# Encoder layer: four plain pairs and 18 block jobs in the up stages, token sums by copies and adding transfers

### What is the reference?

```python
def swiglu_ffn(x, w_gate_up, w_down):
    g, u = jnp.split(x @ w_gate_up, 2, axis=-1)
    return (jax.nn.silu(g) * u) @ w_down

r = x + 0.5 * rms_norm(swiglu_ffn(rms_norm(x, norm_ffn1_pre), w_ffn1_gate_up, w_ffn1_down), norm_ffn1_post)
...
r = r + 0.5 * rms_norm(swiglu_ffn(rms_norm(r, norm_ffn2_pre), w_ffn2_gate_up, w_ffn2_down), norm_ffn2_post)
```

### Which lines change?

In each up stage the fifth plain pair becomes an eighteenth block job. With an even number of jobs the buffers of a job are chosen by `side(j)`, so that the last job lies where it lay, and some weight buffers move. The four token sums were VectorE subtractions and additions; now ScalarE copies one operand (three of four with the sign turned) into the place of the sum, and a transfer that GpSimd issues adds the other in memory. The order of work on VectorE and ScalarE before the first job is rearranged.

```diff
-    NCL = 5
+    NCL = 4
     NJ = KF - NCL
+    def side(j):
+        return (NJ - 1 - j) % 2
+    B_ORDER = (1, 0, 2, 3, 4, 5, 6)
...
-            return (odd_blocks if j % 2 else even_blocks)[:, part, first:last, :]
+            return (odd_blocks if side(j) else even_blocks)[:, part, first:last, :]
...
+            def token_adds(n):                                            # GpSimd
+                pool.wait_ge(t_made, 4 * n + 3)
+                nc.gpsimd.dma_start(t_raw[:, 3], x12[:], accum_op=ALU.add).then_inc(t3_added, 16)
+                pool.wait_ge(t_made, 4 * n + 4)
+                nc.gpsimd.dma_start(t_raw[:, 4], t_raw[:, 0], accum_op=ALU.add).then_inc(t4_added, 16)
+                pool.wait_ge(t3_added, 16 * (n + 1))
+                nc.gpsimd.dma_start(t_raw[:, 2], t_raw[:, 3], accum_op=ALU.add).then_inc(t2_added, 16)
+            def last_token_add(n):
+                pool.wait_ge(t2_added, 16 * (n + 1))
+                nc.gpsimd.dma_start(t_raw[:, 6], t_raw[:, 2], accum_op=ALU.add).then_inc(t6_added, 16)
             def weight_sums(n, s):
+                token_adds(n)
                 for j in range(NJ):
                     if j == 1:
+                        last_token_add(n)
                         continue
...
+            def token_copies(n):                                          # ScalarE
+                for i, (dst, block, sign) in enumerate(((6, t_raw[:, 1], 1.0), (4, x12[:], -1.0),
+                                                        (3, t_raw[:, 5], -1.0), (2, t_raw[:, 0], -1.0))):
+                    act.wait_ge(x_scaled, 4 * n + i + 1)
+                    nc.scalar.activation(t_raw[:, dst], block, ACT.Copy, scale=sign).then_inc(t_made, 1)
+                    if dst == 6:
+                        token_hi(n, 1)
...
                 split_hi(c0 + 6), split_hi(c0 + 7)                        # ScalarE, up_stage
+                token_copies(n)
                 token_hi(n, 0)
                 up_gate(s, 4)
-                token_hi(n, 1)
+                block_hi(n, s, 0, 0)
                 up_gate(s, 5)
-                token_hi(n, 2)
-                up_gate(s, 6)
-                split_hi(c0 + 8), split_hi(c0 + 9)
-                token_hi(n, 3)
-                block_hi(n, s, 0, 0)
-                up_gate(s, 7)
-                token_hi(n, 4)
                 block_hi(n, s, 0, 1)
+                up_gate(s, 6)
+                token_hi(n, 2)
                 block_hi(n, s, 0, 2)
+                token_hi(n, 3)
                 block_hi(n, s, 0, 3)
+                token_hi(n, 4)
                 token_hi(n, 5)
-                up_gate(s, 8)
-                up_gate(s, 9)
+                up_gate(s, 7)
                 token_hi(n, 6)
...
             def token_lo(n, b):                                           # VectorE
-                dve.wait_ge(t_hi_made[n], b + 1)
-                dve.wait_ge(t_made[n], 3 if b == 0 else 4)
+                dve.wait_ge(t_hi_made, 7 * n + B_ORDER.index(b) + 1)
+                if b == 0:
+                    dve.wait_ge(t4_added, 16 * (n + 1))
+                if b == 2:
+                    dve.wait_ge(t6_added, 16 * (n + 1))
+                if b == 3:
+                    dve.wait_ge(t2_added, 16 * (n + 1))
...
                     if j > 1:                                             # VectorE, jobs
                         job_c22(n, j - 1)
+                    if not j:
+                        block_lo(n, s, j + 1, 0)
                     first_sums(n, s, j + 1)
-                    if not j:
+                    if j:
+                        block_lo(n, s, j + 1, 0)
+                    else:
                         second_sums(n, s, j + 1)
-                    block_lo(n, s, j + 1, 0)
...
-                scaled_x(n, ci, B11, B12)                                 # VectorE, up_stage
-                token_block(n, 0)
-                scaled_x(n, ci, B22)
+                scaled_x(n, ci, B12, B22, B11)
                 up_pair(s, 4)
-                token_block(n, 1), token_block(n, 2)
-                token_block(n, 3)
                 up_pair(s, 5)
-                token_lo(n, 0), token_lo(n, 1)
+                token_lo(n, 1)
+                first_sums(n, s, 0)                                       # waits for t_made and t3_added
+                token_lo(n, 0)
                 up_pair(s, 6)
-                split_lo(c0 + 8), split_lo(c0 + 9)
-                first_sums(n, s, 0)
-                token_lo(n, 2)
-                up_pair(s, 7)
                 block_lo(n, s, 0, 0)
                 block_lo(n, s, 0, 1)
                 block_lo(n, s, 0, 2)
-                up_scale(s, 8)
-                up_hidden(s, 8)
-                up_scale(s, 9)
+                token_lo(n, 2)
                 token_lo(n, 3)
-                up_hidden(s, 9)
+                up_pair(s, 7)
                 token_lo(n, 4)
                 block_lo(n, s, 0, 3)
                 jobs(n, s)
...
-                    if p == 1 and j < 2:                                  # TensorE, seven
-                        pe.wait_ge(g_scaled if j == 0 else u_scaled, PAIR0[s] + 2 * NCL)
+                    if p == 1 and j == 0:
+                        pe.wait_ge(u_scaled, PAIR0[s] + 2 * NCL - 1)
+                    if p == 7 and j == 0:
+                        pe.wait_ge(u_scaled, PAIR0[s] + 2 * NCL)
```

More of the change, by code:

```diff
@@ L247, in encoder_layer @@
         x12 = at(RAW + SLOTS * KD * P * 4, ("x12", [P, 4, HT], F32))
-        w_up, s24_first = at(WEIGHTS, ("w_up", [P, 3, 2, KD, P], F32R), ("s24_first", [P, 2, BLK], F32))
+        w_up, s24_first = at(WEIGHTS + JOB, ("w_up", [P, 3, 2, KD, P], F32R), ("s24_first", [P, 2, BLK], F32))
         odd_blocks, even_blocks, kept, s24_rest = at(
@@ L251, in encoder_layer @@
             ("kept", [P, 4, HT], F32), ("s24_rest", [P, 2, BLK], F32))
+        w_fourth = at(WEIGHTS + 16 * KIB, ("w_fourth", [P, 2, KD, P], F32R))
         w_up3 = at(WEIGHTS + 2 * JOB, ("w_up3", [P, 2, KD, P], F32R))
@@ L312, in chunk_part @@
             if c == EARLY[-1] + 1:
-                return w_up[:, 2, part]
+                return w_fourth[:, part]
             return w_up3[:, part] if slot_of[c] == 3 else w_up[:, slot_of[c], part]
@@ L341, in u2_kept_at @@
         def u2_kept_at(j):
-            return kept[:, 2 + j % 2, :]
+            return kept[:, 2 + side(j), :]
         def gate_at(j):
-            return (tG, ssq)[j % 2]
+            return (tG, ssq)[side(j)]
         def up_at(j):
-            return (tU, sq)[j % 2]
+            return (tU, sq)[side(j)]
         def chain_bank(j):
-            return bank[:, j % 2, 0:HT]
+            return bank[:, side(j), 0:HT]
         def second_bank(j):
-            return bank[:, 2 + j % 2, 0:HT]
+            return bank[:, 2 + side(j), 0:HT]
         p2_bank = misc[:, 3, 0:HT]
@@ L437, in encoder_layer @@
         h_made = sem("h_made")
-        x_scaled, t_made = [sem("x_scaled1"), sem("x_scaled2")], [sem("t_made1"), sem("t_made2")]
-        t_hi_made, t_lo_made = [sem("t_hi_made1"), sem("t_hi_made2")], [sem("t_lo_made1"), sem("t_lo_made2")]
+        x_scaled, t_made, t_hi_made, t_lo_made = sem("x_scaled"), sem("t_made"), sem("t_hi_made"), sem("t_lo_made")
+        t2_added, t3_added, t4_added, t6_added = (sem(f"t{b}_added") for b in (2, 3, 4, 6))
         s31_made, s24_made = [sem("s31_made1"), sem("s31_made2")], [sem("s24_made1"), sem("s24_made2")]
@@ L864, in split_hi @@
                     act.wait_ge(unit_done, U0["out"] + 2 * KD - 1)
-                elif c - EARLY[0] in (4, 5, 7):
+                elif c - EARLY[0] in (4, 5, 6, 7):
                     act.wait_ge(unit_done, U0["up2"])
                 elif b is not None:
-                    semaphore, value, per = used(c - 3 if c - EARLY[0] == 6 else b)
+                    semaphore, value, per = used(b)
                     act.wait_ge(semaphore, i * per + value)
@@ L909, in up_gate @@
                 nc.scalar.activation(tG[:, p % 2, :], tG[:, p % 2, :], ACT.Silu).then_inc(gate_act, 1)
+            def token_copies(n):
[5 more added lines that the diff above has]
+                        token_hi(n, 1)
             def token_hi(n, b):
-                act.wait_ge(*((x_scaled[n], 2), (x_scaled[n], 1), (t_made[n], 3), (t_made[n], 2), (t_made[n], 1),
-                              (x_scaled[n], 4), (t_made[n], 4))[b])
-                nc.scalar.activation(t_hi[:, b], t_raw[:, b], ACT.Copy).then_inc(t_hi_made[n], 1)
+                act.wait_ge(*((x_scaled, 4 * n + 4), (x_scaled, 4 * n + 1), (t2_added, 16 * (n + 1)), (t3_added, 16 * (n + 1)),
+                              (t4_added, 16 * (n + 1)), (x_scaled, 4 * n + 3), (t6_added, 16 * (n + 1)))[b])
+                nc.scalar.activation(t_hi[:, b], t_raw[:, b], ACT.Copy).then_inc(t_hi_made, 1)
             def block_hi(n, s, j, m):
@@ L1150, in up_stage @@
                 split_hi(c0 + 6), split_hi(c0 + 7)
+                token_copies(n)
                 token_hi(n, 0)
```

(29 more changed lines are left out.)

### What did one profiled run look like?

How to read it: one execution, slowest core, us unless ns; L and a number is a source line. 1 busy time by engine, 2 the same in 40 slices (tenths; PEclk the granted TensorE clock), 3 DMA queues, 4 the chain that set the end, 5 groups by cost and what they waited for, 6 DMA issues and landing times.

```text
span 1022.3 us, 19883 instructions
## 1 busy us (share of the span) xinstructions
PE 1009.0 (99%) x7923; PEld 990.8 (97%) x7923; DVE 811.6 (79%) x1168; ACT 547.1 (54%) x963; POOL 255.3 (25%) x208
## 2 busy tenths in 40 slices
PE   8999999999999999999999999999999999999997
PEld 7999999999999999999999999999999999999997
DVE  6889877876997789678695898986877699769843
ACT  6455555554645564434555555455555553556664
POOL 4112443341010162000323201344353101015221
PEclk9999999999999999999999999999999999999999
DMA  8313343334972051322234121443343696206102
GB/s 236 105 42 111 97 125 83 112 95 125 248 185 62 2 124 56 90 74 60 66 83 124 42 83 42 125 114 93 89 119 83 158 246 154 63 19 173 39 1 88
DMA packets 199595, 103.21 MB, mean 101 GB/s; under 512 B 12296, under 2 KB 197840, under 8 KB 199504
## 3 DMA queue, kind: packets, MB, share of 16 engines
q1 hardware_dynamic: 199392, 101.82, 37.1%
q10 hardware_dynamic: 112, 0.14, 0.1%
HBM read 99.53 MB, written 2.50 MB: 100 GB/s over the span
## 4 chain that ended last, share of the span: by engine, by line
PE 87%; DVE 7%; DMA 2%; issue 1%; ACT 1%; SPq 1%; POOL 0%; POOLq 0%; DVEq 0%; ACTq 0%
PE bank L2320 9%; PE bank L2323 9%; PE bank L2322 9%; PE bank L2181 7%; PE bank L2183 7%; PE bank L2182 7%; PE bank L2230 5%; PE misc L2371 5%; PE misc L2370 5%; PE misc L2369 5%; PE bank L2369 3%; PE bank L2370 3%; PE bank L2371 3%; PE bank L2254 2%; PE misc L2432 2%; PE misc L2320 1%
## 5 line engine op out<-in xcount | busy, mean ns | idle before, releaser
L793 POOL TENSOR_TENSOR ssq<-ssq,sq 128x272 f32<-128x272 f32 x99 | 91.6, 926 | 195.1 <-ACT sq L875 187.7
L2320 PE MATMUL bank<-t_hi,even_blocks 128*128 128x272 f32 x432 | 125.3, 290 | 0.6 <-ACT kept L952 0.6
L2323 PE MATMUL bank<-t_hi,even_blocks 128*128 128x272 f32 x432 | 125.0, 289 | 0.0
L2322 PE MATMUL bank<-t_lo,even_blocks 128*128 128x272 f32 x432 | 124.4, 288 | 0.0
L815 POOL TENSOR_TENSOR s_rest<-s,raw_up 128x512 f32<-128x512 f32 x30 | 66.2, 2206 | 205.9 <-DVE s L1544 205.9
L2320 PE MATMUL bank<-t_hi,odd_blocks 128*128 128x272 f32 x384 | 111.5, 290 | 0.1
L2323 PE MATMUL bank<-t_hi,odd_blocks 128*128 128x272 f32 x384 | 111.1, 289 | 0.0
L2322 PE MATMUL bank<-t_lo,odd_blocks 128*128 128x272 f32 x384 | 110.5, 288 | 0.0
L2182 PE MATMUL bank<-x_lo,w_split 128*128 128x272 f32 x320 | 92.0, 288 | 0.0
L2320 PEld LDWEIGHTS bank<-t_hi,even_blocks 128*128 128x128 f32 x432 | 81.3, 188 | 1.0 <-issue 1.0
L2322 PEld LDWEIGHTS bank<-t_lo,even_blocks 128*128 128x128 f32 x432 | 81.4, 188 | 0.0
(11 more groups left out here) (372 smaller groups left out, 3381.5 us busy)
## 6 DMA issues: line engine op xcount, KB each, us to landing
raw_up<-w_ffn_gate_up SPq DMA_DIRECT2D x88, 512.0 KB, 5.1
quad<-w_ffn_down SPq DMA_DIRECT2D x48, 512.0 KB, 7.1
raw<-w_in SPq DMA_DIRECT2D x14, 512.0 KB, 4.4
raw<-w_ple_gate SPq DMA_DIRECT2D x8, 512.0 KB, 3.6
odd_raw<-w_ffn_down SPq DMA_DIRECT2D x6, 384.0 KB, 4.3
raw<-w_in SPq DMA_DIRECT2D x8, 256.0 KB, 4.4
raw<-w_out SPq DMA_DIRECT2D x16, 128.0 KB, 3.3
raw<-w_out SPq DMA_DIRECT2D x8, 256.0 KB, 4.3
```

The costliest lines, as they stand in the source:

```text
L793: nc.gpsimd.tensor_tensor(dst, dst, sq[:, s % 2, :], ALU.add).then_inc(summed, 1)
L2320: nc.tensor.matmul(out, hi[:, k, :], x_h, start=(k == 0 and p in (1, 2, 7)), stop=False, skip_group_check=True)
L2322: nc.tensor.matmul(out, hi[:, k, :], x_l, start=False, stop=False, skip_group_check=True)
L2323: mm = nc.tensor.matmul(out, lo[:, k, :], x_h, start=False, stop=(k == 3), skip_group_check=True)
```

### How long did it take before?

| | before |
|---|---|
| median of 3 runs | 1024.27 us (1024.2 to 1024.81) |
| the profiled execution: time, span | 1024.12 us, 1022.3 us |
| TensorE matmul busy | 1009.0 us (99%), 7923 instructions |
| VectorE busy | 811.6 us (79%), 1168 instructions |
| ScalarE busy | 547.1 us (54%), 963 instructions |
| GpSimd busy | 255.3 us (25%), 208 instructions |
| granted clock of TensorE, mean | 0.998 |
| chain that ended last | PE 87%, DVE 7%, DMA 2% |

### What did the forecast say?

TensorE was taken to set the end: 24 fewer matmuls alone would give 1021.2 us. A handover stall of 3 us a stage against 1.5 saved made each 1.4 us slower: 1026.8 us, range 1021.3 to 1032.5.

### Did it help?

The edit cost 0.95% of the run time.

The changed kernel took 1033.86 us (median of 4 runs, 1033.73 to 1034.57) against 1024.24 us before: a ratio of 1.0095 (95% interval 1.0083 to 1.0107), slower by 9.6 us.

The account below looks back on a forecast made before the run.

Parts of the forecast that it names:

- What is saved: Two up stages: swapping a 96-matmul pair for an 84-matmul job removes 12 each, 1.52 us a stage, 3.0 us in all.
- When the last sum lands: Handover, job 0: third adding transfer leaves after GpSimd's weight sums, near 61.8 us, and lands near 67.
- What VectorE's lateness costs: Handover: late low part delays VectorE's following low parts, last pair and second job's blocks; stall 3 us a stage.
- What the third product waits for: Job 0: third product needs, at 67.2 us, the 1.28 us low part that waits for the last adding transfer.
- Its way to the other side: Handover: adding transfers land within 2.5 us, the chain is ready when VectorE reaches it; about 1021.8 us results.

### Why the forecast had the direction and missed the size

The forecast was 1026.8 us, slower by 2.5; measured were 1033.86 us, slower by 9.6. (The forecast's own sum, 3 us of stall less 1.5 saved in each of two stages, would give 1027.2; it states 0.4 less.)

The main cause of the measured outcome is an order of work on ScalarE. The third block product of each up stage must wait for ScalarE's copy of the first product out of PSUM. In the changed kernel this copy stands in ScalarE's program behind the SiLU of the last plain pair, and the changed VectorE program scales that pair only after two token low parts, the first of which waits for the last adding transfer. TensorE had no matmul for 4.2 us in the first up stage and 4.8 us in the second, and behind each gap its granted clock was half for 5.8 and 3.5 us. With the copy alone put ahead of that SiLU the kernel took 1028.65 us, 5.2 us less, the third product began 0.3 us behind the last matmul of the second, and the clock stayed at full. The late transfer is the second cause, worth nearly as much: with the transfer alone made early the kernel took 1029.38 us, 4.5 us less, and with both 1024.53 us, 9.3 us less, a ratio of 1.0001 to the kernel before.

- *What is saved.* Right: 24 matmuls went, 3.0 us at 0.126 us each. The jobs began at 64.2 us, as forecast from a pair of 12.1 us.
- *When the last sum lands.* Nearly right: forecast near 67 us, VectorE went on with it at 65.98. An adding transfer of 544 KB took 4.8 to 5.6 us, where the forecast took the 5.1 us of a plain load of 512 KB as the least (its 557 KB are the same bytes, counted in thousands). GpSimd's two weight sums ended 1.3 us earlier than forecast, at 60.5, and did not hold the transfer: it went out at 61.1, when the adding transfer ahead of it had landed.
- *What VectorE's lateness costs.* Near right in size, and in part by luck: the forecast put the stall at 3 us a stage, all of it from the late transfer, and the order by itself at under 1 us. With the copy early TensorE took 3.3 and 3.6 us a stage more for the first jobs than before. With the transfer early too, 1.5 and 1.7 us remained, from the order by itself, so that the late transfer cost 1.8 and 1.9 us. The direction did not hang on the step that failed: with the copy early the kernel was still slower than before by 4.4 us, inside the forecast's range.
- *What the third product waits for.* This step failed. The forecast took the tokens' low part as the last thing the third product needs and summed VectorE's program only, to a stall of 3 us a stage. That low part was ready near 67.3 us, when TensorE wanted it; the product began at 71.61. The wait on the first product's copy stands in the program that was shown, and the forecast does not walk through ScalarE's order. With the last transfer made early VectorE's wait of 1.8 us was gone, and TensorE still idled 2.4 us until the copy ended.
- *What idle time costs.* Left out: the half clock behind the two gaps, about 4.1 us of the 13.2 that the handovers grew.
- *Its way to the other side.* The forecast had the kernel at 1021.8 us if the adding transfers landed within 2.5 us, so that the sums were ready when VectorE came to them. With the last transfer made early, so that VectorE no longer waited for it, the kernel took 1029.4 us, and with the copy early too 1024.5, a ratio of 1.0001 to the kernel before. So the saved 3 us were not to be had by that way: at the earlier handover the copies, sums and blocks of the first jobs come late for TensorE, and the first jobs took 3.2 us more than before in the two stages together.
- *What the sums by transfers are worth.* With the same swap and the sums on VectorE the kernel took 1036.9 us, 3.0 us more than with copies and transfers. So the transfers are cheaper than VectorE's sums in this order, though the lateness of the last one costs 4.5 us; the earlier handover, with the order around it, opens the gap with either.

### What carries over to other kernels?

When work is taken out ahead of a handover, walk through the program of every engine that releases the next product, not only the busiest one: a short copy behind an operation that waits for another engine inherits that wait. When the trace names a releaser, hold it against the waits that the program has; here the row named a subtraction that ended 0.05 us after the copy that was really waited for. Price an idle stretch of TensorE with the clock that comes after it.

### What was not expected of the hardware?

A gap of 2.4 us between matmuls on TensorE was followed by half the granted clock (0.50), as gaps of 4.2 and 4.8 us were, while with gaps of 0.6 and 0.9 us the clock stayed at 1.00. After the gaps of 4.2 and 4.8 us full clock came back at different times, 5.8 and 3.9 us after the restart.

GpSimd's sum of 128x512 took 1.29 us in the changed kernel while VectorE was idle for most of it, against 2.2 us for the next sum of the same shape, with VectorE at work. In the kernel before, a VectorE subtraction of 128x1024 took 2.32 us (from 68.33) while a GpSimd sum ran from 68.19 to 69.57, and 1.21 us in the next two of its shape. That the two engines slow each other is argued from these rows; no run tests it.
